# Two-by-two tile schemes for the projections of the second block, with their sums on VectorE

### What is the reference?

```python
def _hybrid_mixer(x, rel_bias, w_in, b_in, w_attn_proj, w_ret_proj, w_out):
    z = jnp.einsum('bsd,dc->bsc', x, w_in) + b_in
    q_a, k_a, v_a, q_r, k_r, v_r, g_r, gate_a, gate_b = jnp.split(z, SPLIT_POINTS, axis=-1)
    ...  # y_a: windowed attention of q_a, k_a, v_a in three groups of six heads
    y_r = _retention(q_r, k_r, v_r)  # four heads, then a norm over each head's 512 channels
    y_b = jax.nn.silu(g_r) * y_r
    merged = (jax.nn.sigmoid(gate_a) * (y_a @ w_attn_proj)
              + jax.nn.sigmoid(gate_b) * (y_b @ w_ret_proj))
    return merged @ w_out

def second_block(x, ...):
    for l in range(2):
        mix = _hybrid_mixer(x, rel_bias, w_in[l], b_in[l], w_attn_proj[l], w_ret_proj[l], w_out[l])
        x = _layer_norm(ALPHA * x + mix, ln1_g[l], ln1_b[l])
        ffn = _swiglu(x, w_ffn_gate[l], w_ffn_up[l], w_ffn_down[l])
        x = _layer_norm(ALPHA * x + ffn, ln2_g[l], ln2_b[l])
    return x
```

### Which lines change?

The slots of qk_a, v_a, qk_r, g_r and gate, 38 in each layer, are laid out in quarters (output half by input half) and multiplied by seven products of quarter blocks: four input tiles each, 128 moving columns, so 28 products in place of 16. VectorE makes the four 512-wide sums of the weights two slots ahead, the sums of the inputs at the start of each layer (four, 512 wide), and puts the seven products together; ScalarE takes the first product out with the bias. The seven products need two accumulator banks a slot, so the projections take banks 0 to 3, and attention and retention move from banks 2 to 7 into banks 4 to 7, with additional waits. The weight sums lie in memory that g_r and the gates, or qk_a and v_a, use at other times. v_r stays as it was. The sums for each layer's first slot are put into the norm ahead of it.

```diff
...
@@ -73,9 +73,9 @@
            ("o_out", 4, 1, "cols", "o_w_out", 0, 0)]
 STREAM += _seven("f2_1", "ffn2_w_gu", DFF, "ffn2_w_down", 1)
 for _l in range(2):
-    STREAM += [(f"qk_a{_l}", 9, 1, "cols", "w_in_2", _l, 0), (f"v_a{_l}", 5, 1, "cols", "w_in_2", _l, 2304),
-               (f"qk_r{_l}", 8, 1, "cols", "w_in_2", _l, 3456), (f"v_r{_l}", 8, 1, "cols", "w_in_2", _l, 5504),
-               (f"g_r{_l}", 8, 1, "cols", "w_in_2", _l, 7552), (f"gate{_l}", 8, 1, "cols", "w_in_2", _l, 9600),
+    STREAM += [(f"qk_a{_l}", 9, 1, "quarters_cols", "w_in_2", _l, 0), (f"v_a{_l}", 5, 1, "quarters_cols", "w_in_2", _l, 2304),
+               (f"qk_r{_l}", 8, 1, "quarters_cols", "w_in_2", _l, 3456), (f"v_r{_l}", 8, 1, "cols", "w_in_2", _l, 5504),
+               (f"g_r{_l}", 8, 1, "quarters_cols", "w_in_2", _l, 7552), (f"gate{_l}", 8, 1, "quarters_cols", "w_in_2", _l, 9600),
                (f"ap{_l}", 4, 1, "flat", "w_attn_proj_2", _l, 0), (f"rp{_l}", 8, 1, "tall", "w_ret_proj_2", _l, 0),
                (f"out{_l}", 4, 1, "cols", "w_out_2", _l, 0)]
...
+        PROJECTIONS = {"qk_a": (0, 0), "v_a": (9, None), "qk_r": (14, 18), "g_r": (22, 34), "gate": (30, 50)}
+
+        def stage_of(name):
+            return name[:-1], int(name[-1])
+
+        def projected_at(s, name):
+
+            base, l = stage_of(name)
+            return 38 * l + PROJECTIONS[base][0] + s.l + 1
+
+        def bias_at(s, name):
+
+            base, l = stage_of(name)
+            return 66 * l + PROJECTIONS[base][1] + 2 * s.l
+
+        def projection_sums(s, name):
+            return (late_sums if name[0] == "g" else early_sums)[:, s.n % 2]
+
+        def projection_quads(s, name):
+            return (late_quads if name[0] == "g" else early_quads)[:, s.n % 2]
+
+        def quarters_bank(s):
+            return ps[:, 2 * s.par:2 * s.par + 2, :].rearrange("p a b -> p (a b)").rearrange("p (a t) -> p a t", t=P)
...
+        cursor[0] = 15360
+        early_sums, early_quads, row_steps = take(2, 4, 512), take(2, 4, P), take(5, P)
+        cursor[0] = 0
+        late_sums, late_quads = take(2, 4, 512), take(2, 4, P)
+        h_sums = y[:, 0].rearrange("p k t -> p (k t)").rearrange("p (i j t) -> p i j t", i=4, j=4)
...
-                linear(f"qk_a{l}", h1, SEQ, ready=lambda k: f"act.{normed}_y{k}")
-                linear_tok(f"v_a{l}", h1)
-
-                def half_slot(s, name, m, by_token):
+
+                def projected(s, name, numbers):
+
+                    base, _ = stage_of(name)
+                    sums = projection_sums(s, name)
+                    early, late = slice(0, P), slice(P, SEQ)
+                    weights = {1: quarter(s, 0), 2: quarter(s, 1), 4: quarter(s, 3), 5: sums[:, 0], 6: sums[:, 1],
+                               7: sums[:, 2], 3: sums[:, 3]}
+                    inputs = {1: lambda j: h1(j)[:, early], 2: lambda j: h1(4 + j)[:, early], 3: lambda j: h1(4 + j)[:, late],
+                              5: lambda j: h_sums[:, 0, j], 6: lambda j: h_sums[:, 1, j], 7: lambda j: h_sums[:, 2, j],
+                              4: lambda j: h_sums[:, 3, j]}
+                    for number in numbers:
+                        if number == 1:
+                            pe.wait_ge(landed[s.pos], landed_by(name, s))
+                            pe.wait_ge(psum_free, s.group + 1)
+                        if number == 5:
+                            pe.wait_ge(projection_summed, projected_at(s, name))
+                        if base == "qk_a" and s.l == 0 and number > 3:
+                            pe.wait_ge(*past(f"dve.h{l}_in{number}"))
+                        for j in range(4):
+                            if base == "qk_a" and s.l == 0 and number < 3:
+                                pe.wait_ge(*past(f"act.{normed}_y{j + 4 * (number - 1)}"))
+                            w, x = weights[number][:, j * P:(j + 1) * P], inputs[number](j)
+                            last = mm(quarters_bank(s)[:, REGION[number]], *((x, w) if base == "v_a" else (w, x)),
+                                      start=(j == 0 and number in (1, 5)), stop=(j == 3), skip_group_check=True)
+                    if numbers[-1] == 4:
+                        last.then_inc(slots_used, 1)
+
+                def half_tokens(s, name, m):
                     if m == 0:
                         pe.wait_ge(landed[s.pos], landed_by(name, s))
                         pe.wait_ge(psum_free, s.group + 1)
                     for k in range(KD):
-                        if by_token:
-                            w, x = h1(k)[:, m * P:(m + 1) * P], ring[:, s.pos, k * 256:(k + 1) * 256]
-                        else:
-                            w, x = ring[:, s.pos, (2 * k + m) * P:(2 * k + m + 1) * P], h1(k)
-                        last = mm(tile_of(s, m), w, x, start=(k == 0), stop=(k == KD - 1))
+                        last = mm(ps[:, 2 * s.par, m * SEQ:(m + 1) * SEQ], h1(k)[:, m * P:(m + 1) * P],
+                                  ring[:, s.pos, k * 256:(k + 1) * 256], start=(k == 0), stop=(k == KD - 1))
                     if m == 1:
                         last.then_inc(slots_used, 1)
+
+                HALF = ((1, 2, 5, 7), (6, 3, 4))
...
                     nk = P * (qt + 1)
                     if n:
                         pe.wait_ge(*past(f"dve.s{l}_{n - 1}"))
-                    else:
-                        pe.wait_ge(psum_free, released(f"v_a{l}"))
+                    elif l == 0:
+                        pe.wait_ge(*past("dve.dist_bias"))
+                    if n >= 2:
+                        pe.wait_ge(*past(f"act.pt{l}_{n - 2}"))
                     for g in range(3):
                         tile = (g * HEADS + hd) // 2
-                        last = mm(ps[:, 2 + g // 2, (g % 2) * SEQ:(g % 2) * SEQ + nk],
+                        last = mm(ps[:, 4 + g // 2, (g % 2) * SEQ:(g % 2) * SEQ + nk],
                                   qk_a[rows, tile, qt * P:(qt + 1) * P], qk_a[rows, 9 + tile, 0:nk],
...
                     if n:
                         pe.wait_ge(*past(f"act.pt{l}_{n - 1}"))
+                    if n + 1 < len(QT):
+                        pe.wait_ge(*past(f"dve.s{l}_{n + 1}"))
                     nb = 3 * (qt + 1)
                     for b in range(nb):
                         g, kt = b // (qt + 1), b % (qt + 1)
-                        last = nc.tensor.transpose(ps[:, 4 + b // 4, (b % 4) * P:(b % 4 + 1) * P],
+                        last = nc.tensor.transpose(ps[:, 5 + (b + 2) // 4, (b + 2) % 4 * P:((b + 2) % 4 + 1) * P],
                                                    sc_sb[:, n % 2, g * SEQ + kt * P:g * SEQ + (kt + 1) * P], ident[:])
                     last.then_inc(*step(f"pe.pt{l}_{n}"))
 
...
+                for name in (f"qk_a{l}", f"v_a{l}"):
+                    for s in slots_flat(name):
+                        projected(s, name, HALF[0] + HALF[1])
                 with_attention = [(s, f"{n}{l}") for n in ("qk_r", "v_r") for s in slots_flat(f"{n}{l}")]
                 for i in range(HALVES):
                     s, name = with_attention[i // 2]
-                    half_slot(s, name, i % 2, name[0] == "v")
+                    if i < 16:
+                        projected(s, name, HALF[i % 2])
+                    else:
+                        half_tokens(s, name, i % 2)
                     n_s, n_t, n_v = attention_at(i)
                     if n_s is not None:
...
-                    half_slot(s, name, i % 2, False)
+                    projected(s, name, HALF[i % 2])
...
+                def first_product(s, name):
+
+                    act.wait_ge(slots_used, s.n + 1)
+                    f(projection_quads(s, name)[:, 3], quarters_bank(s)[:, 0], ACT.Identity, bias=V("b_in", bias_at(s, name))) \
+                        .then_inc(*step(f"act.{s.key}_one"))
+
+                for s in slots_flat(f"qk_a{l}"):
+                    first_product(s, f"qk_a{l}")
+                qk_r_slots = list(slots_flat(f"qk_r{l}"))
+                gate_slots = [(s, f"{n}{l}") for n in ("g_r", "gate") for s in slots_flat(f"{n}{l}")]
                 for i in range(HALVES):
                     n_s, n_t, n_v = attention_at(i)
+                    if i % 2 and i < 16:
+                        first_product(qk_r_slots[i // 2], f"qk_r{l}")
                     if n_s is not None:
...
-            def norm(name, segs, gains):
+            def norm(name, segs, gains, meanwhile=None):
+                if meanwhile:
+                    whole_sum(*meanwhile)
                 v.wait_ge(*past(f"act.{name}_std"))
...
+            def projection_sum(s, name, part):
+
+                both, less, own, rest = (projection_sums(s, name)[:, i] for i in range(4))
+                if part == 0:
+                    v.wait_ge(landed[s.pos], landed_by(name, s))
+                    tt(both, quarter(s, 2), quarter(s, 3), ALU.add).then_inc(*step(f"dve.both_{s.key}"))
+                    tt(own, quarter(s, 0), quarter(s, 2), ALU.subtract)
```

(185 more changed lines are left out.)

6 lines of the change are left out of this document (3 added, 3 removed).

### What does the profiler show before the change?

How to read it: one execution, slowest core, us unless ns; L and a number is a source line. 1 busy time by engine, 2 the same in 40 slices (tenths; PEclk the granted TensorE clock), 3 DMA queues, 4 the chain that set the end, 5 groups by cost and what they waited for, 6 DMA issues and landing times.

```text
span 3449.6 us, 57320 instructions
## 1 busy us (share of the span) xinstructions
PE 3296.2 (96%) x24946; PEld 2745.3 (80%) x24946; DVE 1626.5 (47%) x2985; ACT 504.0 (15%) x979; POOL 869.1 (25%) x710
## 2 busy tenths in 40 slices
PE   4999999889999899999999999999999999999998
PEld 1444445478888799999889988888899888888998
DVE  6533453366666266474647512322176213321573
ACT  2000001133333111110121001111010101120111
POOL 1000000022222167666026600000066200000564
PEclk7999999999999799999999999999999999999999
DMA  7554663200000044444324573333444443324343
GB/s 299 185 193 183 248 239 109 76 6 6 6 6 6 21 143 168 159 171 171 138 93 166 198 241 130 110 122 121 142 148 172 166 146 110 121 96 158 137 168 122
DMA packets 69769, 465.95 MB, mean 135 GB/s; under 512 B 7360, under 2 KB 10048, under 8 KB 16793
## 3 DMA queue, kind: packets, MB, share of 16 engines
q1 hardware_dynamic: 52272, 368.07, 30.0%
q0 software_dynamic: 12192, 87.03, 6.7%
q10 hardware_dynamic: 5065, 7.27, 0.7%
HBM read 456.58 MB, written 5.77 MB: 134 GB/s over the span
## 4 chain that ended last, share of the span: by engine, by line
PE 89%; DVE 8%; ACT 2%; issue 1%; DMA 1%; POOL 0%; DVEq 0%; ACTq 0%; POOLq 0%
PE ps L721 29%; PE ps L615 25%; PE ps L1108 13%; PE ps L749 4%; PE ps L627 2%; PE ps L795 1%; PE ps L782 1%; PE ps L801 1%; DVE arena L1706 1%; PE ps L1122 1%; PE ps L1172 1%; PE ps L1064 1%; PE ps L1150 1%; PE ps L842 1%; PE ps L895 1%
## 5 line engine op out<-in xcount | busy, mean ns | idle before, releaser
L564 POOL TENSOR_TENSOR arena<-ring 128x512 f32<-128x512 f32 (+1 forms) x170 | 230.0, 1353 | 1516.9 <-DMA ring<-in_w_fx_gu 1061.0
L721 PE MATMUL ps<-arena 128*128 128x128 f32 x4400 | 521.7, 275 | 4.2 <-DVE arena L1573 2.6
L721 PEld LDWEIGHTS ps<-arena 128*128 128x128 f32 x4400 | 505.7, 192 | 6.1 <-DVE arena L1573 3.5
L615 PE MATMUL ps<-y,ring 128*128 128x512 f32 (+1 forms) x1408 | 468.5, 494 | 36.6 <-ACT y L1247 28.9
L615 PEld LDWEIGHTS ps<-y,ring 128*128 128x128 f32 x1408 | 269.9, 193 | 233.9 <-issue 192.2
L1108 PE MATMUL ps<-h,ring 128*128 128x256 f32 x1536 | 343.7, 380 | 0.0
L1108 PEld LDWEIGHTS ps<-h,ring 128*128 128x128 f32 x1536 | 289.6, 190 | 41.9 <-issue 2.7
L721 PE MATMUL ps<-arena,ring 128*128 128x128 f32 x2200 | 275.0, 275 | 0.0
L615 PE MATMUL ps<-arena,ring 128*128 128x256 f32 (+1 forms) x864 | 263.1, 466 | 1.4 <-DVE arena L1733 1.4
L721 PEld LDWEIGHTS ps<-arena,ring 128*128 128x128 f32 x2200 | 260.9, 192 | 0.5
L570 POOL TENSOR_TENSOR arena<-ring,arena 128x512 f32<-128x512 f32 (+1 forms) x170 | 246.6, 1450 | 13.3
(11 more groups left out here) (318 smaller groups left out, 4220.0 us busy)
## 6 DMA issues: line engine op xcount, KB each, us to landing
ring<-in_w_f_gu SPq DMA_DIRECT2D x88, 1024.0 KB, 4.8
arena<-in_ada_t POOLq DMA_DIRECT2D x72, 1024.0 KB, 5.2
ring<-in_w_fx_gu SPq DMA_DIRECT2D x44, 1024.0 KB, 4.8
ring<-in_w_f_down SPq DMA_DIRECT2D x36, 1024.0 KB, 4.8
ring<-in_w_fx_down SPq DMA_DIRECT2D x24, 1024.0 KB, 4.8
ring<-in_w_qk_a SPq DMA_DIRECT2D x18, 1024.0 KB, 4.8
ring<-in_w_qk_r SPq DMA_DIRECT2D x16, 1024.0 KB, 4.8
ring<-in_w_v_r SPq DMA_DIRECT2D x16, 1024.0 KB, 4.8
```

What stands on the lines that cost most here:

```text
L564: nc.gpsimd.tensor_tensor(both, quarter(s, 2, n), quarter(s, 3, n), ALU.add) \
L615: last = mm(out, w, rhs_, start=(k == 0 and s.opens), stop=(k == kts - 1 and s.closes))
L721: last = mm(out, weights[number][:, j * P:(j + 1) * P], inputs[number](base + j), start=(s.opens and j == 0 and number in (1, 5)), stop=(s ...
```

### How long did it take before?

| what | before |
|---|---|
| time, median of 3 runs (lowest to highest) | 3448.58 us (3446.51 to 3449.95) |
| the profiled execution's own time; its span | 3451.5 us; 3449.6 us |
| TensorE busy | 3296.2 us (96%) |
| VectorE busy | 1626.5 us (47%) |
| ScalarE busy | 504.0 us (15%) |
| GpSimd busy | 869.1 us (25%) |
| chain of work that ended last, TensorE's share | 89% |
| of it `linear` (L615), `half_slot` (L1108), `linear_tok` (L627) | 25%, 13%, 2% |
| of it `seven` (L721) | 29% |
| mean granted clock of TensorE, as a share of full speed | 0.984 |

### Faster or slower?

The edit hardly moved the run time (-0.18%).

| what | before | after |
|---|---|---|
| median of 20 runs each (lowest to highest), us | 3450.63 (3446.51 to 3457.13) | 3444.53 (3436.84 to 3449.50) |
| ratio after / before | | 0.9982, 95% interval 0.9976 to 0.9988 |
| span of the profiled execution, us | 3449.6 | 3446.2 |
| TensorE busy, us | 3296.2 | 3253.5 |
| VectorE busy, us | 1626.5 | 1881.6 |

A forecast was written before the change was run, and what follows sets the result against it. The prediction took TensorE to bound the kernel where the change acts. From 3448.6 us it took off 49 us for 76 slots and added 5 us of costs, giving 3404 us, 8 times in 10 between 3397 and 3420 us.

The forecast's parts named there:

- 76 slots give back 0.65 us each, 49 us: Changed projection slots, 38 a layer: 28 products of 128 columns every 6.25 us instead of 6.90 us, saving 49 us.
- All of it on the path, because TensorE is what everything waits for: Changed slots in both layers: the whole 49 us saving was taken to shorten the kernel's time.
- VectorE has room, and the waits on accumulator banks are over in time: Changed slots: VectorE fits 5.3 us into 6.25 us, or up to 8 into 9.5 beside attention; bank waits end in time.
- the bound of 5.3 us: VectorE's added work per changed slot: about 2.7 us of four weight sums plus at most 2.6 us of narrow sums.
- up to 8 us: VectorE's work per slot beside attention, including 2 to 3 us of softmax work, against a slot of 9.5 us.
- The input sums cost about 1.5 us at each layer's start: Each layer's start: four new input sums at 0.68 us, partly behind the first eight products, costing about 1.5 us.
- The sum, near 3404 us: Whole kernel: 3448.6 us less 49 us saved plus 5 us of added costs.
- The strongest way to a slower kernel is that VectorE falls behind: Beside attention and retention, 64 slots each stall TensorE 1.5 us, taking back 96 us, about 3500 us; slower: chance 0.05.

### Why was the prediction wrong?

The main cause of the measured outcome: ScalarE's wait for one transfer to memory (the write of attention's distance biases) stood in its queue ahead of a step that the change newly put on the critical chain. In the first layer TensorE stood still for 38.7 us because of it and went on at half clock, which together took back 41.2 us of some 46 us gained. With the wait and the load behind it moved past eight of the first products, and nothing else touched, the kernel took 3403.7 us in place of 3444.5 us, against 3449.9 us before.

- *76 slots give back 0.65 us each, 49 us.* Right in mechanism, and close in size. The new slots come every 6.25 us where the old ones came every 6.90 us, and beside attention 0.66 us a slot was gained. The second layer as a whole gained 23.5 us, of 38 x 0.65 = 24.7 us, with what it newly costs at its start taken off.
- *All of it on the path, because TensorE is what everything waits for.* This is the step that failed. TensorE was the bound only as long as the next engine emptied the accumulators in time. The change put ScalarE between TensorE and VectorE, for the first product with its bias, and the sum had no term for ScalarE at all. Its 0.37 us a slot looks negligible, but its queue was blocked for 46 us (the write is issued at 2004.9 us, the wait ends at 2051.3 us) just when the first slots came. The accumulators hold two slots, so TensorE ran on for two and stopped. With the first products of the first layer's nine query and key slots given to VectorE instead, and ScalarE's wait left in place, the kernel took 3401.9 us; with the write made twice, the standstill became 83.4 us and the time 3486.4 us.
- *VectorE has room, and the waits on accumulator banks are over in time.* Right, and with more to spare than the bound of 5.3 us said: a slot costs it 3.8 us where the slots follow without a gap. Beside attention the bound was added up as up to 8 us, though 5.3 us and 2 to 3 us make up to 8.3 us; with the blocked wait moved away, VectorE was busy there for 6.3 us of the 9.4 us of a slot. TensorE's waits in the kernel after name none for attention's or retention's banks.
- *The input sums cost about 1.5 us at each layer's start.* Somewhat too high. In the second layer the first slot took 7.70 us (2741.83 us to its first product's copy at 2749.53 us), against 7.42 us before, so 0.3 us more, or 0.9 us beside what a slot should gain. The sums of the inputs themselves made TensorE wait for 0.6 us in the first layer and for nothing in the second. What lengthened the second layer's first slot is not shown; its first 16 records took 3.20 us in place of 1.95 us, while ScalarE was still writing the normed inputs that they read.
- *The sum, near 3404 us.* Without the blocked queue the kernel takes 3403.7 us, but part of that closeness is luck. The two layers then gained 46.3 us (22.8 and 23.5 us), so what the 76 slots cost beside their 49 us was 3 us and not 5 us. The kernel before has a median of 3450.6 us over 20 runs and not the 3448.6 us that the sum started from. The two differences of 2 us cancel. The range of 3397 to 3420 us held that kernel, not the one that was timed.
- *The strongest way to a slower kernel is that VectorE falls behind.* It did not come about. The wait that did come was on ScalarE, an engine that was busy for 15% of the span and whose queue was not looked at.

The evidence stood in the trace before: ScalarE idle for 50.10 us, released by the transfer to memory, in the very stretch in which the first changed slots run. It was harmless there because ScalarE had no part in the projections. The Trainium skill, "Trainium Architecture — The Big Picture", section "Inside one NeuronCore", says that each engine has its own instruction stream, and that the streams meet only at semaphores. The traces agree: ScalarE's nine first products waited behind its own earlier wait, although TensorE had finished two of their slots by about 2017 us. The Trainium skill, "DMA: Bandwidth & Descriptors", section "Rules for kernel authors", advises to issue a transfer early, compute, and wait on its semaphore late. Moving that wait back, with the load behind it, is worth 40.8 us here.

### What carries over to other kernels?

When a change gives an engine a new link in the critical chain, read that engine's queue from its last instruction ahead of the link: look for waits on transfers there, above all long ones that cost nothing so far. Here an engine with 15% busy time was unavailable for 46 us; such idle time costs nothing only while nobody stands behind it. Put waits for slow transfers as late in the queue as their users allow, or give the new link to the engine that has room at that moment.

### What did the runs show of the hardware that was not expected?

A write of 4,608 KB from the chip's on-chip memory to device memory, issued by ScalarE in one transfer, took 44.5 to 52.5 us until the wait was over. It took 49.5, 51.8 and 52.5 us in the three kernels that loaded weights all the while (the kernel before, the one with the first products on VectorE, and the one with the wait moved), 46.4 us in the kernel after, whose weight loads stopped during it, 46.6 us for the first of the two writes in the kernel that writes twice, and 44.5 us for the second of them, made while TensorE stood still and no weights were loaded. That is 90 to 106 GB/s for the write itself (4,608 x 1,024 bytes over 52.5 and 44.5 us). So the write is slow by itself, and some us slower beside the weight loads. That the standstill was shortened because the weight loads stopped fits these times; no run tests it by itself.

A restart behind the standstill ran at half clock: the granted clock was 0.50 from 2050 to 2060 us in the kernel after, and 1.00 over the same stretch in the kernel without the standstill.
